# Three of twelve modulation chunk pairs, moved to the second mixer's entry

### What does this kernel compute?

```python
def first_block(x, w_in, ...):
    mix = hybrid_mixer(h, w_in[l], ...)              # h @ w_in, 1024 x 5632, then two attentions
    h = layer_norm(DEEPNORM_ALPHA * h + mix, ln1_g[l], ln1_b[l])
    ffn = moe(h, router_w[l], router_b[l], expert_w_up[l], expert_b_up[l], expert_w_down[l], expert_b_down[l])
    return layer_norm(DEEPNORM_ALPHA * h + ffn, ln2_g[l], ln2_b[l])

def second_block(x, c, ...):
    mod = silu(c) @ w_ada[l] + b_ada[l]              # 1024 x 6144
    sh1, sc1, g1, sh2, sc2, g2 = jnp.split(mod[:, None, :], 6, axis=-1)
    h = rms_norm(x, norm1_g[l]) * (1 + sc1) + sh1
    proj = h @ w_in[l]
    ...
    x = x + g1 * (mixed @ w_out[l])
    h2 = rms_norm(x, norm2_g[l]) * (1 + sc2) + sh2
    return x + g2 * (mlp(h2))
```

### What does the change do?

Pairs 7, 8 and 9 of the modulation chunks (the upper half of the second shift `sh2`, and the second scale `sc2`) are no longer loaded and multiplied in the first mixer. The other nine stand behind chunks 6, 8, 9, 11, 12, 14, 15, 17 and 18 of `w_in`. The six late chunks are loaded by the experts' queue program, behind chunk 0 of the second mixer and ahead of its chunks 1 to 4, each as soon as its slot is free of expert weights; places 1 and 2 swap their slots. Their products take the place of the five and the two unread ones, in bank 3, and are copied, turned and added to `mod` during the second mixer's projections. The other hunks carry this: the bias is turned in banks 4 to 7, `pick` and a second window and accumulator live in other memory, and the scale of the second norm is made later.

```diff
--- before.py
+++ after.py
@@ -46,7 +46,7 @@
 PER = 12
 CHUNKS = 6
 PLACES = 9
-PLACE_SLOT = {0: 6, 1: 0, 2: 2, 3: 8, 4: 10, 6: 4}
+PLACE_SLOT = {0: 6, 1: 2, 2: 0, 3: 8, 4: 10, 6: 4}
 EXTRA, MORE = 5, 7
 PAIR = 2 * CHUNKS
 PAIRS = E // 2
@@ -125,7 +125,10 @@
 IN_ORDER = [8, 9, 6, 7, 0, 1, 2, 3, 4, 5, 10, 11, 12, 13] + list(range(14, 22))
 N_IN = len(IN_ORDER)
 N_ADA = 12
-ADA_FROM = 8
+ADA_LATE = (7, 8, 9)
+ADA_AT = dict(zip((6, 8, 9, 11, 12, 14, 15, 17, 18), (a for a in range(N_ADA) if a not in ADA_LATE)))
+ADA_ORDER = list(ADA_AT.values())
+LATE_SLOTS = ((4, 5), (2, 6), (1, 3))
 
 
 def first_order():
@@ -133,8 +136,8 @@
     out = []
     for i in range(N_IN):
         out.append(("in", i))
-        pair = i - 1 - ADA_FROM
-        if 0 <= pair < N_ADA:
+        pair = ADA_AT.get(i - 1)
+        if pair is not None:
             two = [("ada", 2 * pair), ("ada", 2 * pair + 1)]
             out += two if len(out) % RING1 < RING1 - 1 else two[::-1]
     assert out.count(("ada", 2 * N_ADA - 1)) == 1
@@ -143,6 +146,7 @@
 
 FIRST = first_order()
 N_FIRST = len(FIRST)
+FIRST_LOADS = [sum(i % RING1 == n and kind != "out" for i, (kind, _) in enumerate(FIRST)) for n in range(RING1)]
 PE_BRANCH = 0
 X_HG = 3
 X_M = 4
@@ -230,7 +234,7 @@
         if i >= RING1:
             kind, c = FIRST[i - RING1]
             if kind == "ada":
-                sp.wait_ge(k.ada_step, c // 2 + 1)
+                sp.wait_ge(k.ada_step, ADA_ORDER.index(c // 2) + 1)
             elif kind == "in":
                 sp.wait_ge(k.w_low1, 2 * c + 2)
         kind = FIRST[i][0]
@@ -288,20 +292,26 @@
     slots = [FIRST.index(("ada", 2 * pair + n)) % RING1 for n in range(2)]
     for c in range(2):
         first_arrived(k, pe, "ada", 2 * pair + c)
+    ada_products(nc, k, 7, k.cwin, pair, slots, pair == ADA_ORDER[0], pair == ADA_ORDER[-1])
+
+
+def ada_products(nc, k, bank, cwin, pair, slots, first, last_pair):
+
+
     w = k.ring[:, slots[0]:slots[1] + 1:slots[1] - slots[0], :].rearrange("p s (k n) -> p s k n", k=KD)
     for q in range(KD):
         g = 32 * (q % 4)
-        last = nc.tensor.matmul(k.ps[g:g + 32, 7, :].rearrange("p (s n) -> p s n", s=2),
-                                k.cwin[:, q, 31 - pair:63 - pair], w[:, :, q, :], start=(pair == 0 and q < 4),
-                                stop=(pair == N_ADA - 1 and q >= 4), skip_group_check=True)
+        last = nc.tensor.matmul(k.ps[g:g + 32, bank, :].rearrange("p (s n) -> p s n", s=2),
+                                cwin[:, q, 31 - pair:63 - pair], w[:, :, q, :], start=(first and q < 4),
+                                stop=(last_pair and q >= 4), skip_group_check=True)
     last.then_inc(k.ada_step, 1)
 
 
-def ada_turn(nc, k, pe):
-
-    pe.wait_ge(k.ada_copied, 1)
+def ada_turn(nc, k, pe, n, acc, bank):
+
+    pe.wait_ge(k.ada_copied, n)
     for m in range(4):
-        last = nc.tensor.matmul(k.ps[:, 6, m * 32:(m + 1) * 32], k.ada_acc[:, m * P:(m + 1) * P], k.pick[:, :],
+        last = nc.tensor.matmul(k.ps[:, bank, m * 32:(m + 1) * 32], acc[:, m * P:(m + 1) * P], k.pick[:, :],
                                 start=True, stop=True)
     last.then_inc(k.ada_summed, 1)
 
@@ -578,13 +588,13 @@
                         outputs(at[0] - 16)
                     if at == (21, 0):
                         pe.wait_ge(o_evac, 4)
-                        ada_turn(nc, k, pe)
+                        ada_turn(nc, k, pe, 1, k.ada_acc, 6)
                     if at == (20, 1):
                         pe.wait_ge(on_ready, 1)
                         pe.wait_ge(o_evac, 3)
                         transpose_tokens(nc, k, k.flat[:, 1536:2560], k.on, 0, HEADS).then_inc(turned, 1)
-                if 0 <= i - ADA_FROM < N_ADA:
-                    ada_rows(nc, k, pe, i - ADA_FROM)
+                if i in ADA_AT:
+                    ada_rows(nc, k, pe, ADA_AT[i])
 
         @blk.scalar
         def _(act):
@@ -677,7 +687,7 @@
                     nc.scalar.activation(k.hgs[:, :, :], k.hgs[:, :, :], ACT.Sigmoid)
                     nc.scalar.activation(k.gates[:, 0:8, :], k.gates[:, 0:8, :], ACT.Sigmoid)
                 if i == N_IN - 1:
-                    act.wait_ge(k.ada_step, N_ADA)
+                    act.wait_ge(k.ada_step, len(ADA_ORDER))
                     act_copy(nc, k.ada_acc[:, :], k.ps[:, 7, :]).then_inc(k.ada_copied, 1)
                 evacuate(i)
             later(N_IN - 1)
@@ -1054,10 +1064,9 @@
                 ins = nc.gpsimd.affine_select(out=v, in_=v, compare_op=ALU.not_equal, fill=1.0, base=-(GW - 1),
                                               pattern=[[1, GW]], channel_multiplier=1)
             link(ins)
-            for n, (row, gain) in enumerate(((SCALE1, "n1"), (SCALE2, "n2"))):
-                v = k.ada[:, n * KD:(n + 1) * KD]
-                link(nc.gpsimd.tensor_scalar(v, k.mod[:, row:row + KD], 1.0, None, ALU.add))
-                nc.gpsimd.tensor_tensor(v, v, k.cols[:, ROWS[gain]:ROWS[gain] + KD], ALU.mult)
+            v = k.ada[:, 0:KD]
+            link(nc.gpsimd.tensor_scalar(v, k.mod[:, SCALE1:SCALE1 + KD], 1.0, None, ALU.add))
+            nc.gpsimd.tensor_tensor(v, v, k.cols[:, ROWS["n1"]:ROWS["n1"] + KD], ALU.mult)
             pool.wait_ge(k.bcast_in, 16 * len(k.broadcasts))
             link(nc.gpsimd.tensor_copy(k.posf[:, :], k.pos[:, :]))
             for i, f in enumerate(k.inv):
@@ -1278,10 +1287,19 @@
                 sp.dma_start(dst, at).then_inc(k.bm_in, 16)
             for dst, at in k.late_loads:
                 sp.dma_start(dst, at).then_inc(k.ln_in, 16)
-            for i, slot in enumerate(LATE):
+            def load_slot(i):
                 src, kt, cols = k.last[i]
-                sp.wait_ge(used, done + slot_free(slot))
+                sp.wait_ge(used, done + slot_free(LATE[i]))
                 sp.dma_start(slot_last(k, i, kt, cols), src).then_inc(k.last_in[i], 16)
+
+            load_slot(0)
+            for n, (pair, slots) in enumerate(zip(ADA_LATE, LATE_SLOTS)):
+                for c, slot in sorted(enumerate(slots), key=lambda x: slot_free(x[1])):
+                    sp.wait_ge(used, done + slot_free(slot))
+                    sp.dma_start(k.ring[:, slot, :].rearrange("p (k n) -> p k n", k=KD), k.ada_chunks[2 * pair + c])\
+                        .then_inc(k.first_in[n], 16)
+            for i in range(1, len(LATE)):
+                load_slot(i)
 
         @blk.tensor
         def _(pe):
@@ -1564,23 +1582,31 @@
                                                    k.ident[:, :])
                 return last
 
+            def late_rows(n):
+                pe.wait_ge(k.first_in[n], 16 * (FIRST_LOADS[n] + 2))
+                ada_products(nc, k, 3, k.late_cwin, ADA_LATE[n], LATE_SLOTS[n], n == 0, n == len(ADA_LATE) - 1)
+
             pe.wait_ge(k.bm_in, 16 * len(k.bm_loads))
             for b in range(4):
-                nc.tensor.matmul(k.ps[:, b, :], k.flip[:, :], bias_window(k, b // 2, b % 2),
+                nc.tensor.matmul(k.ps[:, 4 + b, :], k.flip[:, :], bias_window(k, b // 2, b % 2),
                                  start=True, stop=True).then_inc(bm_done, 1)
-            fill(nc, k, 4, k.gB[:, 0, 0:512], 5)
-            for t in range(TT):
+            pe.wait_ge(k.ada_copied, 2)
+            for n in range(2):
+                late_rows(n)
+            for t in range(TT):
+                pe.wait_ge(bm_out, t + 1)
                 pe.wait_ge(xn_ready, t + 1)
                 for m in range(KD):
                     last = nc.tensor.transpose(k.flat[:, 2048 + t * D + m * P:2048 + t * D + (m + 1) * P],
                                                xn[:, t, m * P:(m + 1) * P], k.ident[:, :])
                 last.then_inc(xnT_done, 1)
-            pe.wait_ge(bm_out, 2)
-            fill(nc, k, 3, k.gB[:, 0, 0:512], 2)
+            late_rows(2)
             pe.wait_ge(hT_ready, 3 + 2 * TT)
             projection(0)
             for i in range(1, 4):
                 split_projection(i)
+                if i == 1:
+                    ada_turn(nc, k, pe, 3, k.late_acc, 7)
             half_projection(4, 0)
             pe.wait_ge(ck_n, 1)
             transpose_tokens(nc, k, k.flat[:, 2048:3328], proj[:, :, 768:1408], 0, 5).then_inc(ck_t, 1)
@@ -1666,6 +1692,7 @@
                 turn(i)
                 if i == 0:
                     pe.wait_ge(qT_ready, 1)
+                    pe.wait_ge(k.ada_copied, 4)
                     split_projection(L_CONV + 2)
                 if i >= 1:
                     values(i - 1)
@@ -1700,7 +1727,7 @@
             bm = k.bm[:, :, :, :].rearrange("p t h n -> p (t h n)")
             for b in range(2):
                 act.wait_ge(bm_done, 2 * b + 2)
-                act_copy(nc, bm[:, b * 1024:(b + 1) * 1024], k.flat[:, b * 1024:(b + 1) * 1024]).then_inc(bm_out, 1)
+                act_copy(nc, bm[:, b * 1024:(b + 1) * 1024], k.flat[:, (2 + b) * 1024:(3 + b) * 1024]).then_inc(bm_out, 1)
             for t in range(TT):
                 act.wait_ge(x_ready, t + 1)
```

(20 more changed lines are left out.)

### Where does the old version spend its time?

How to read it: one execution, slowest core, us unless ns; L and a number is a source line. 1 busy time by engine, 2 the same in 40 slices (tenths; PEclk the granted TensorE clock), 3 DMA queues, 4 the chain that set the end, 5 groups by cost and what they waited for, 6 DMA issues and landing times. The chain is left out here.

```text
span 1529.6 us, 19821 instructions
## 1 busy us (share of the span) xinstructions
PE 1423.6 (93%) x7981; PEld 838.8 (55%) x7981; DVE 591.9 (39%) x1030; ACT 444.9 (29%) x577; POOL 39.1 (3%) x80
## 2 busy tenths in 40 slices
PE   8999999999999999988988988989988999899998
PEld 8988798344334434323423423323333788788887
DVE  4985447211210211210210210210211786677765
ACT  5654533121111112111111111111111536454343
POOL 2000030000000000000000000000000022000000
PEclk9999999999999999999999999999999999999999
DMA  9598999899999999999999999999999361345552
GB/s 283 171 299 272 327 334 397 361 426 429 427 428 428 428 428 428 429 428 428 429 428 429 428 429 428 429 428 429 428 427 382 104 191 56 99 150 193 192 187 88
DMA packets 126901, 516.46 MB, mean 338 GB/s; under 512 B 6869, under 2 KB 95294, under 8 KB 102238
## 3 DMA queue, kind: packets, MB, share of 16 engines
q1 hardware_dynamic: 126558, 514.64, 84.6%
q10 hardware_dynamic: 288, 1.05, 0.2%
HBM read 514.62 MB, written 1.05 MB: 337 GB/s over the span
## 5 line engine op out<-in xcount | busy, mean ns | idle before, releaser
L1307 PE MATMUL ps<-ring,xg 128*64 128x512 f32 x1456 | 324.8, 595 | 27.3 <-DMA ring<-in_expert_w_up 23.2
L1450 DVE TENSOR_TENSOR glu<-ps,bupT 128x512 f32<-128x512 f32 x32 | 22.1, 692 | 717.5 <-PE ps L1316 717.5
L1307 PEld LDWEIGHTS ps<-ring,xg 128*64 128x64 f32 x1456 | 101.7, 137 | 244.8 <-issue 186.2
L86 ACT ACTIVATE hrow<-ps 128x1024 f32<-128x1024 f32 x32 | 32.7, 1023 | 474.4 <-PE ps L1307 474.4
L1332 PE MATMUL ps<-ring,act 128*64 128x512 f32 x608 | 136.8, 597 | 1.2 <-ACT y L86 1.1
L2134 PE MATMUL ps<-h_halves,w_hi 128*128 128x512 f32 x352 | 123.1, 394 | 1.1 <-DVE h_halves L2287 1.1
L2236 DVE TENSOR_TENSOR w_lo<-ring,w_hi 128x2048 fp32r<-128x2048 f32 x36 | 82.5, 2291 | 61.2 <-ACT w_hi L86 61.2
L1307 PE MATMUL ps<-more,xg 128*64 128x512 f32 x416 | 93.1, 595 | 8.4 <-DMA more<-in_expert_w_up 7.2
L2136 PE MATMUL ps<-h_halves,w_lo 128*128 128x256 f32 x352 | 98.7, 280 | 0.0
L86 ACT ACTIVATE y<-ps 64x512 f32<-64x512 f32 x64 | 37.8, 591 | 182.8 <-PE ps L1332 182.5
L86 ACT ACTIVATE w_hi<-ring 128x2048 fp32r<-128x2048 f32 (+1 forms) x38 | 70.7, 1864 | 60.0 <-PE ps L2136 32.6
(11 more groups left out here) (409 smaller groups left out, 2218.1 us busy)
## 6 DMA issues: line engine op xcount, KB each, us to landing
ring<-in_expert_w_up SPq DMA_DIRECT2D x91, 2048.0 KB, 36.8
ring<-in_expert_w_down SPq DMA_DIRECT2D x38, 2048.0 KB, 39.3
more<-in_expert_w_up SPq DMA_DIRECT2D x26, 2048.0 KB, 35.5
more<-in_expert_w_down SPq DMA_DIRECT2D x16, 2048.0 KB, 38.8
ring<-in_w_in SPq DMA_DIRECT2D x29, 1024.0 KB, 9.0
ring<-in_w_ada SPq DMA_DIRECT2D x24, 1024.0 KB, 6.5
x_xT_xn<-in_expert_w_up SPq DMA_DIRECT2D x11, 2048.0 KB, 36.9
ring<-in_w_gu SPq DMA_DIRECT2D x22, 1024.0 KB, 5.1
```

Of the source, the lines that this page charges most:

```text
L86: return nc.scalar.activation(out, x, ACT.Copy)
L1307: last = nc.tensor.matmul(up[a2 * CAP:(a2 + 1) * CAP, u, :], k.xg[:, q, h * CAP:(h + 1) * CAP], w[:, c:c + 512], start=(q == 0), stop=(q = ...
L1450: link(nc.vector.tensor_tensor(k.glu[:, :, :, :], g, b[:, 0].to_broadcast(wide), ALU.add))
```

### What were the times without the change?

| what | before |
|---|---|
| median of 3 runs | 1532.1 us |
| lowest and highest | 1530.83, 1532.83 us |
| the profiled execution: time, span | 1531.5 us, 1529.6 us |
| TensorE busy, share of the span | 1423.6 us, 93% |
| VectorE, ScalarE busy | 591.9 us (39%), 444.9 us (29%) |
| share of the hardware queue that carries the weights | 84.6% of 16 engines, 514.64 MB |

### Did it help?

The edit cost 1.1% of the run time.

The changed kernel takes 1550.44 us (median of 4 runs, 1547.93 to 1551.82) against 1532.46 us before (median of 4 runs, one more than in the table above): a ratio of 1.0113, 95% interval 1.01 to 1.0127, so about 18 us slower. The predicted range ended at 1550 us, so the measured time stands at its very edge. The profiled execution took 1551.59 us, with a span of 1549.9 us.

The account below looks back on a forecast made before the run. TensorE was taken to bound the first mixer and the full queue the second mixer's entry: 18 us later, less 6.5 us, plus about 0.5 us, is 12 us more, giving 1544 us, range 1537 to 1550 us.

Parts of the forecast that it names:

- the price of the transfers: At the second mixer's entry, six 1 MB chunks ahead of chunk 1 in the full queue delay its start by 18 us.
- issuer or landing: At the second mixer's start, both the issuer's end and chunk 1's landing move by 18 us, with no slack.
- The products are nearly free there: At the second mixer's entry, the late products cost nothing, as they replace seven unread ones.
- the term for the first mixer, 6.5 us: In the first mixer, three pairs fewer and shorter transfer waits start the expert stage and all behind it 6.5 us earlier.
- the prediction's two terms there: In the first mixer, three pairs fewer save TensorE about 5.6 us, and waits on transfers up to 1.5 us more.
- the second mixer itself, 0.5 us: In the second mixer, the copy, the turn and the second addition add about 0.5 us.
- The predicted 12 us: Whole kernel: 18 us later start of the second mixer, less 6.5 us, plus about 0.5 us, is 12 us more.

### Why was the prediction right on the direction and short on the size?

**The main cause, as measured.** The change is slower because six 1 MB transfers were added to what the queue's issuer must hand over before the experts' block may end. The queue is full there, so each issue takes as long as a transfer (3.09 us in the median), and every engine waits for the issuer. The issuer's end moved from 1183.80 to 1201.55 us and the second mixer's start from 1184.23 to 1201.99, with no engine busy from 1190 to 1200 us. Without these six transfers, and with all the rest of the change in place, the kernel took 1531.02 us, 2.5 us less than the kernel before on the same chip instead of 18 us more, and the second mixer started at 1183.7 us.

**Right: the price of the transfers.** The prediction took six chunks at 3.0 us each, 18 us, from the rate in a single stretch at the experts' end. Measured against the end of the experts' arithmetic, the start of the second mixer moved from 0.53 us behind it to 18.49 us behind it: 18.0 us. Whether the issuer or a landing set the start did not matter for this term, since both move by six transfers.

**Left open there, settled since: issuer or landing.** The prediction named both the issuer's end and the landing of chunk 1, which ScalarE reads first. With chunk 1 put ahead of the six again the second mixer still started 0.43 us behind the issuer's end (1197.94 us); with the issue of the six moved into the next block it started at 1183.2 us. It was the issuer.

**Right: the products are nearly free there.** With the transfers gone, the three late groups of products took 5.6 us where the unread ones had taken 6.3, and the kernel was 0.25% faster than before (ratio 0.9975). The unread products had one use that the prediction left out: with less to do TensorE waited longer before the transposes, its clock fell (granted 0.83 from 1190 to 1200 us), and the first projection came 1.2 us later behind the start. That the shorter work caused it is read from the rows, not tried.

**Wrong: the term for the first mixer, 6.5 us.** This is the step that failed. The prediction counted TensorE's 5.6 us for three pairs plus waits for transfers as saved, and then let the saving pass whole through the expert stage. In the trace it was 3.05 us at the first expert load and 0.20 us at the end of the experts. Three more traces with the same first mixer have 3.7, 4.0 and 5.1 us at the first load and 0.4, 0.9 and 3.3 us at the end, never 6.5. From the first expert load to the experts' end it took 970.4 us before the change, and 972.2 to 973.8 in the five traces behind it. Two things took the saving:

- The spread sets the first pair behind chunk 6. That moved TensorE's scores in chunks 8 to 10, which VectorE waits for, by 2 us: VectorE starts on them at 88.69 us and not at 86.54, and from there it has hardly a gap (busy 19.06 of the 20 us from 100 to 120, 16.95 before). TensorE made those 2 us good by having no pair behind chunk 10, reached chunk 12 no later than before, and waited 2.5 us for VectorE's factors. A pair's time saved there is handed to VectorE. Behind that wait TensorE's clock stood at half, 1.2 GHz, for about 7 us (0.69 in 108 to 110, 0.50 in 110 to 114, 0.60 in 114 to 116 us), 0.57 over these 8 us; the three other traces with the spread have 0.57, 0.79 and 0.79. With the nine pairs behind chunks 8 to 16, and without the six transfers, VectorE started at 86.54 us again, the wait was 0.3 us, the clock stayed whole, and the first expert load went out 7.5 us earlier than before the change. That is close to what the prediction's two terms there (5.6 us and up to 1.5) add up to, so they fitted that order of the pairs and not the one in the change. So TensorE's share of busy time, which stood at 100% around there, did not show that VectorE bound the next chunks.
- At the experts' entry TensorE came earlier, but the small load of the expert bias, which is issued when the experts' block starts and shares the queue with the first 2 MB loads, landed 5.7 us after its issue (4.9 us before). TensorE waited 2.34 us for it, where before it waited 1.53 us for ScalarE, and the clock then fell there too: 64 products took 15.65 us and not 13.95. That is 0.8 + 1.7 = 2.5 us of the 3.2 us by which the gather of the tokens was early. An execution of another variant, with the same wait but a whole clock, took 13.95 us for the products, and its expert stage was 1.1 us shorter (972.2 us against 973.3), so the second part is the clock's and not certain in every execution. The bias load was not moved, so the first part is read from the traces alone. Another 0.5 us went between the first expert and the last; where is open.

**Short: the second mixer itself, 0.5 us.** From its start to the end of the span it takes 347.9 us and not 345.4, 2.5 us more. After 19.8 us without work TensorE started at half clock (granted 0.61 from 1200 to 1210 us), and the eight bias products took 6.58 us instead of 3.68; the first projection came 15.3 us behind the start, against 13.7 us before. The rest comes in the projections, where the copy, the turn and the sum stand. They were not tried apart, and 2.5 us is one execution's value: in the trace without the six transfers, and in that with the six behind chunks 1 to 4, the same distance is 346.5 and 346.0 us, and in that with the nine pairs behind chunks 8 to 16 it is 349.2 us.

The Trainium skill's page "TensorE: Matmul & The Clock Gate", in Part 1, says that an idle TensorE is put at half of its 2.4 GHz and that products issued then run at half the rate. The trace agrees: 6.58 us against 3.68 us for the same eight instructions.

The sum with the terms as the two traces have them: 18.0 us for the issuer, less 0.2 us from the first mixer, plus 2.5 us in the second, is 20.3 us, which is the difference of the two spans (1549.9 and 1529.6). The median of the runs moved by 18.0 us. The predicted 12 us had the first term right and missed 6.3 us on the second and 2.0 us on the third, in that execution.

### What carries over to other kernels?

Before moving loads to a place where TensorE is idle, ask what the queue does there: idle arithmetic and a full queue at a block's end mean that the loads are what is waited for, and 6 MB cost 18 us here. A transfer in a block is paid for by its issue as well: with the queue full the issuer is held for the transfer's time, and a block that ends for all engines together waits for it, so loads that only the next block needs are issued in the next block (9 us of loss instead of 18 here). And a saving on the busiest engine is worth only what lies between it and the next engine: don't move its products ahead of one that the other engine waits for, and don't let it run into a wait: behind waits of 2.3 to 2.5 us its clock fell as well in most of these traces.

### What did the runs show of the hardware?

With the queue full, one issue of a 1 MB transfer kept the issuing engine for 2.76 to 13.0 us, median 3.09 us, the pace at which 1 MB landed (the 13.0 us are the first issue, behind the last expert weights), as the changed kernel's row for the six late issues shows (durations in ns; the landing counts from the issue):

```profile
L1299 SPq DMA_DIRECT2D ring<-in_w_ada x6: 2758/3090/12999, 1160.0 to 1186.5; - x6
...
DMA to landing us min/median/max: 11.9/12.1/23.6
```

The experts' 2 MB loads, which landed 37.0 us after their issue in the median, did not hold it:

```profile
L1227 SPq DMA_DIRECT2D ring<-in_expert_w_down x38: 327/333/369, 271.0 to 1131.2; - x38
...
DMA to landing us min/median/max: 7.7/37.0/41.9
```

At 428 GB/s, 37.0 us are about 16 MB under way, and at 348 GB/s, 12.1 us are about 4.2 MB (both are estimates from these rows). So it is not the bytes under way that hold the issuer. The experts' loads move in large packets (42.78 MB in 2937 packets from 700 to 800 us), the chunks in packets of about 1 KB (3.48 MB in 3523 from 1190 to 1200 us); that the number of packets counts is a guess that no run tried.

The Trainium skill's page "DMA: Bandwidth & Descriptors", in the section "Issuing engines are not separate DMA queues", calls the sequencer's time to start a transfer "usually small relative to the DMA itself". For the six chunks this does not hold in the trace: 3.09 us of issue stood for 3.0 us of transfer. For the experts' loads one by one it does: 0.33 us of issue for a 2 MB load, which takes about 4.9 us at 428 GB/s.

The same wait of TensorE is not always followed by half the clock. Behind the 2.3 to 2.4 us wait for the expert bias the granted clock from 260 to 270 us was 0.83 in four traces and 1.00 in the fifth (the late chunks behind chunks 1 to 4), so one variant may lose the 1.7 us in one execution and not in another; the four runs of the fifth took 1545.62, 1545.64, 1548.16 and 1548.56 us, but only one was profiled. Behind the 2.5 us wait for VectorE it fell in all four traces that have that wait.
